# Mixture of experts: two experts at a time, and two neighbouring weight rows in each partition

**Profile.** The page is one execution under the profiler, slowest core; times in us unless marked ns, Lnnn a source line. Parts: engine busy times, 40 slices in busy tenths (PEclk is TensorE's granted clock), DMA queues, the critical chain, the costliest instruction groups (busy, mean ns, idle before and its releaser), DMA issues.

```text
span 1499.6 us, 16322 instructions
## 1 busy us (share of the span) xinstructions
PE 1416.6 (94%) x6562; PEld 542.2 (36%) x6562; DVE 414.1 (28%) x663; ACT 279.0 (19%) x519; POOL 34.2 (2%) x42
## 2 busy tenths in 40 slices
PE   7997788997788999999999999999999999999998
PEld 3476444344442333333333333333333333333332
DVE  1347720134042222223222222222222222222223
ACT  2135233113321111111111111111111111111110
POOL 0012400000000000000000000000000000000000
PEclk9998778998987999999999999999999999999999
DMA  9151078742183999999999999999999999999992
GB/s 346 72 194 39 1 259 338 255 174 90 56 336 143 368 382 394 377 394 397 399 389 385 400 399 401 391 387 397 397 401 400 381 395 390 382 395 384 382 390 85
DMA packets 95533, 470.19 MB, mean 314 GB/s; under 512 B 6401, under 2 KB 6657, under 8 KB 60660
## 3 DMA queue, kind: packets, MB, share of 16 engines
q1 hardware_dynamic: 93812, 463.69, 78.8%
q0 software_dynamic: 1696, 6.14, 1.3%
HBM read 463.94 MB, written 5.88 MB: 313 GB/s over the span
## 4 chain that ended last, share of the span: by engine, by line
PE 90%; DVE 5%; ACT 4%; issue 1%; DMA 0%; SPq 0%; DVEq 0%; ACTq 0%
PE PS L907 30%; PE PS L943 16%; PE PS L887 7%; PE PS L869 6%; PE PS L837 4%; PE PS L363 4%; PE PS L663 3%; PE PS L390 2%; PE PS L917 2%; PE PS L705 2%; PE PS L878 1%; PE PS L623 1%; PE PS L932 1%; PE PS L952 1%; PE PS L717 1%; ACT arena L1681 1%
## 5 line engine op out<-in xcount | busy, mean ns | idle before, releaser
L907 PE MATMUL PS<-ring,arena 128*64 128x512 f32 x1792 | 410.7, 600 | 0.8 <-ACT arena L1779 0.8
L1463 DVE TENSOR_TENSOR X<-X,PS 128x1024 f32<-128x1024 f32 (+1 forms) x99 | 120.3, 1217 | 695.9 <-PE PS L887 695.9
L943 PE MATMUL PS<-ring,arena 128*64 128x512 f32 x1024 | 241.6, 615 | 0.0
L907 PEld LDWEIGHTS PS<-ring,arena 128*64 128x64 f32 x1792 | 120.6, 137 | 276.1 <-issue 276.1
L1791 ACT ACTIVATE arena<-arena 128x512 f32<-128x512 f32 x32 | 20.1, 629 | 553.9 <-DVE arena L1484 553.9
L943 PEld LDWEIGHTS PS<-ring,arena 128*64 128x64 f32 x1024 | 69.7, 140 | 147.4 <-issue 120.9
L887 PE MATMUL PS<-arena 64*128 64x512 f32 x396 | 111.2, 640 | 0.9 <-ACT arena L1799 0.9
L869 PE MATMUL PS<-arena 128*64 128x512 f32 (+1 forms) x396 | 98.1, 613 | 2.9 <-issue 2.9
L837 PE MATMUL PS<-arena 32*64 32x512 f32 x264 | 71.3, 618 | 0.0
L887 PEld LDWEIGHTS PS<-arena 64*128 64x128 f32 x396 | 30.0, 184 | 80.6 <-issue 80.6
L907 PE MATMUL PS<-arena 128*64 128x512 f32 x256 | 57.6, 592 | 0.0
(11 more groups left out here) (323 smaller groups left out, 1083.4 us busy)
## 6 DMA issues: line engine op xcount, KB each, us to landing
ring<-in_w_gate_up SPq DMA_DIRECT2D x112, 2048.0 KB, 11.8
ring<-in_w_down SPq DMA_DIRECT2D x64, 2048.0 KB, 10.0
arena<-in_w_gate_up SPq DMA_DIRECT2D x16, 2048.0 KB, 15.0
ring<-in_w_in SPq DMA_DIRECT2D x6, 2048.0 KB, 17.2
ring<-in_cache_win_k SPq DMA_DIRECT2D x8, 1024.0 KB, 7.1
ring<-in_cache_win_v SPq DMA_DIRECT2D x8, 1024.0 KB, 10.8
ring<-in_w_out SPq DMA_DIRECT2D x2, 2048.0 KB, 13.8
ring<-in_cache_mem_k SPq DMA_DIRECT2D x4, 1024.0 KB, 7.7
```

Source lines behind the costliest of these rows:

```text
L907: last = mm(PS[64 * half:64 * half + 64, nb, :], XT[:, k, :], w[:, k % 2, c:c + 512], start=False, stop=k == KT - 1, tile_position=(0, 64 ...
L943: last = mm(PS[64 * half:64 * half + 64, 5, :], AT[:, k % 4, 64 * (k // 4):64 * (k // 4) + 64], w[:, k % 4, half * 512:(half + 1) * 512], ...
L1463: v.tensor_tensor(x, x, PS[0:n, b:b + 2, :], ALU.add).then_inc(sem("scatter_added"), 1)
```

**Starting point.**

| | before |
|---|---|
| time, median of 3 runs | 1507.58 us (1504.48 to 1508.64) |
| span of the profiled execution | 1499.6 us |
| TensorE matmul busy | 1416.6 us (94%) |
| VectorE busy | 414.1 us (28%) |
| ScalarE busy | 279.0 us (19%) |
| moved by DMA | 470.19 MB, mean 314 GB/s |
| chain of waits that ended last | TensorE 90%, VectorE 5%, ScalarE 4% |

**Reference program.**

```python
tok = h.reshape(n_tok, d)
logits = tok @ w_router + b_router
top_val, top_idx = lax.top_k(logits, TOP_K)
top_w = jax.nn.softmax(top_val, axis=-1)
...
def expert_block(args):
    xe, e = args
    gu = xe @ w_gate_up[e] + b_gate_up[e]      # (rows, 1024) @ (1024, 2048)
    g = jnp.minimum(gu[:, 0::2], SWIGLU_LIMIT)
    u = jnp.clip(gu[:, 1::2], -SWIGLU_LIMIT, SWIGLU_LIMIT)
    act = (u + 1.0) * (g * jax.nn.sigmoid(SWIGLU_ALPHA * g))
    return act @ w_down[e] + b_down[e]         # (rows, 1024) @ (1024, 1024)
...
out = jnp.zeros((n_tok, d), jnp.float32).at[row_tok].add(yb.reshape(n_rows, d) * row_w[:, None])
```

**Change tried.** Two experts form a pair. Gathered rows, activations and results of the two stand side by side, so that 128 rows are filled instead of 64. Gather and scatter use the whole array; in the weight matmuls the two halves of the array hold the two experts. The weights come in chunks of 2 MB, twelve per pair, alternating between the experts, through the same seven buffers; each partition takes two neighbouring rows, so a run is 16 KB for gate/up and 8 KB for down, and the features are brought into that order when rows are kept. The gate/up bias is one step with four groups of 32 rows. The down bias is loaded into the result rows of a first scatter, with the tokens' weights as its matrix, ahead of the loop. Activations are worked in four slices of 256. The sample rows are summed in a separate tile, in four groups of 32 partitions. The core of the diff, new lines (what they replace is in the listing above):

```diff
+        BUFFERS = (4, 5, 0, 1, 2, "spare", 3)
+        CHUNK_AT = (0, 1, 2, 3, 4, 5, 6, 1, 2, 3, 4, 5)
...
+            def weights(c, rows, cols):
+                b = BUFFERS[CHUNK_AT[c]]
+                w = SPARE if b == "spare" else ring[:, b, :]
+                return w.rearrange("p (t n) -> p t n", t=rows)[:, :, 0:cols]
+            def chunk_loaded(it, c):
+                b = BUFFERS[CHUNK_AT[c]]
+                n = it * CHUNK_AT.count(CHUNK_AT[c]) + (1 if c < 7 else 2)
+                if b == "spare":
+                    pe.wait_ge(sem("spare_loaded"), n * 16)
+                else:
+                    pe.wait_ge(sem(f"slot{b}_loaded"), 16 * slot_loads(len(UNITS), b) + n * 16)
             def gather(n):
                 pe.wait_ge(sem("sel_ready"), n + 1)
+                for t in range(2):
                     for half in range(2):
+                        mm(PS[:, 4 + half, :], SEL[:, t].rearrange("p a s -> p (a s)"),
+                           XN[:, t, half * 512:(half + 1) * 512], start=t == 0, stop=False)
+                for half in range(2):
+                    r = slice(32 * half, 32 * half + 32)
+                    last = mm(PS[:, 4 + half, :], SEL[r, 2].rearrange("p a s -> p (a s)"),
+                              XN[r, 2, half * 512:(half + 1) * 512], start=False, stop=True,
+                              tile_position=(32 * half, 0))
                 last.then_inc(sem("gathered"), 1)
             def turn_gathered(n):
+                pe.wait_ge(sem("xg_kept"), 2 * n + 2)
+                for half in range(2):
+                    for c in range(4):
+                        k = 4 * half + c
+                        last = nc.tensor.transpose(PS[:, 4 + half, c * P:(c + 1) * P], XG[:, k * P:(k + 1) * P], ident)
+                    last.then_inc(sem("xg_turned"), 1)
+            def scatter(q, t, banks=(6, 7)):
+                if banks == (6, 7):
+                    pe.wait_ge(sem("scatter_added"), 3 * q + t + 1)
+                if t < 2:
+                    for half in range(2):
+                        last = mm(PS[:, banks[half], :], SW[:, t * P:(t + 1) * P], YB[:, half * 512:(half + 1) * 512],
+                                  start=True, stop=True)
+                else:
+                    for c in range(4):
+                        last = mm(PS[32 * c:32 * c + 32, banks[0], 0:256], SW[:, SEQ:NTOK], YB[:, c * 256:(c + 1) * 256],
+                                  start=True, stop=True, tile_position=(0, 32 * c))
+                last.then_inc(sem("scattered"), 1)
+            def turn_acts(it, c):
+                pe.wait_ge(sem("act_ready"), 4 * it + c + 1)
+                if c >= 2:
+                    pe.wait_ge(sem("at_ready"), 4 * it + c - 1)
+                for t in range(2):
+                    last = nc.tensor.transpose(PS[:, 6 + c % 2, t * P:(t + 1) * P], AC[:, c, t * P:(t + 1) * P], ident)
+                last.then_inc(sem("act_turned"), 1)
+            def down(it, c):
+                if c % 2 == 0:
+                    for a in range(2):
+                        chunk_loaded(it, 8 + c + a)
+                pe.wait_ge(sem("at_ready"), 4 * it + c + 1)
+                for t in range(2):
+                    for half in range(2):
+                        for a in range(2):
+                            w = weights(8 + c // 2 * 2 + a, 4, D)
+                            last = mm(PS[64 * a:64 * a + 64, 4 + half, :], AT[:, 2 * c + t, 64 * a:64 * a + 64],
+                                      w[:, 2 * (c % 2) + t, half * 512:(half + 1) * 512],
+                                      start=c == 0 and t == 0, stop=c == 3 and t == 1, tile_position=(0, 64 * a))
+                if c % 2 == 1:
+                    last.then_inc(sem("weights_used"), 1)
+            def expert_pair(it, q):
+                pe.wait_ge(sem("erow_ready"), it + 1)
+                pe.wait_ge(sem("gu_kept"), 4 * it + 1)
                 for c in range(4):
+                    r = slice(32 * c, 32 * c + 32)
+                    mm(PS[:, c, :], EROW[r].rearrange("p a s -> p (a s)"), BGU[r, :], start=True, stop=False,
+                       tile_position=(32 * c, 0))
+                pe.wait_ge(sem("xt_ready"), 2 * q + 2)
                 for k in range(KT):
                     j = k // 2
+                    if k % 2 == 0:
+                        for a in range(2):
+                            chunk_loaded(it, 2 * j + a)
+                    for c in range(4):
+                        for a in range(2):
+                            w = weights(2 * j + a, 2, 2 * FF)
+                            last = mm(PS[64 * a:64 * a + 64, c, :], XT[:, k, 64 * a:64 * a + 64],
+                                      w[:, k % 2, c * 512:(c + 1) * 512],
+                                      start=False, stop=k == KT - 1, tile_position=(0, 64 * a))
+                    if k % 2 == 1:
+                        last.then_inc(sem("weights_used"), 1)
                     if k == 1:
                         pe.wait_ge(sem("y_rows_ready"), it + 1)
                         pe.wait_ge(sem("sw_ready"), it + 1)
+                        scatter(q, 0)
                     elif k == 3:
+                        scatter(q, 1)
                     elif k == 5:
+                        scatter(q, 2)
                         pe.wait_ge(sem("selw_ready"), it + 1)
                         for t in range(3):
                             n = ROWS[t]
+                            turned = nc.tensor.transpose(PS[:, 7, COL0[t]:COL0[t] + n],
                                                          SELW[0:n, t].rearrange("p a s -> p (a s)"), ident[0:n, 0:n])
                         turned.then_inc(sem("sw_turned"), 1)
+                    elif k == 6:
+                        gather(q + 1)
+                turn_gathered(q + 1)
+                pe.wait_ge(sem("sw_ready"), it + 2)
+                pe.wait_ge(sem("scatter_added"), 3 * q + 4)
+                turn_acts(it, 0)
+                turn_acts(it, 1)
+                pe.wait_ge(sem("xt_ready"), 2 * q + 4)
+                for c in range(4):
+                    down(it, c)
+                    if c < 2:
+                        turn_acts(it, c + 2)
...
             with pe.Fori(0, npass) as r:
                 pe.wait_ge(sem("sw_cleared"), r + 1)
+                gather(r * (NPAIR + 1))
+                turn_gathered(r * (NPAIR + 1))
+                with pe.Fori(0, NPAIR) as h:
+                    expert_pair(r * NPAIR + h, r * (NPAIR + 1) + h)
+                pe.wait_ge(sem("xt_ready"), (r + 1) * (NPAIR + 1) * 2)
+                pe.wait_ge(sem("sw_ready"), r * NPAIR + NPAIR + 1)
+                pe.wait_ge(sem("y_rows_ready"), r * NPAIR + NPAIR + 1)
                 for t in range(3):
+                    scatter(r * (NPAIR + 1) + NPAIR, t, LAST_BANKS[t])
...
+            def select(n, h):
                 if n is not None:
                     dve.wait_ge(sem("gathered"), n)
+                pos = POSM[:, bass.ds(h * 2, 2), :].rearrange("p a t -> p t a")
+                v.tensor_tensor(SEL, bc(bc(cst("iota64"), 1, 2), 1, 3), bc(pos, 3, SLOTS),
                                 ALU.is_equal).then_inc(sem("sel_ready"), 1)
+            def expert_rows(h):
+                v.tensor_copy(EROW, bc(cst("expert")[:, bass.ds(h * 2, 2)], 2, SLOTS)).then_inc(sem("erow_ready"), 1)
...
+                with dve.Fori(0, NPAIR) as h:
+                    it = r * NPAIR + h
+                    q = r * (NPAIR + 1) + h
+                    gw = GW[:, bass.ds(h * 2, 2), :].rearrange("p a t -> p t a")
+                    dve.wait_ge(sem("sw_turned"), it + 1)
+                    dve.wait_ge(sem("sel_ready"), q + 1)
+                    v.tensor_tensor(SELW, SEL, bc(gw, 3, SLOTS), ALU.mult).then_inc(sem("selw_ready"), 1)
+                    dve.wait_ge(sem("selw_ready"), it + 1)
+                    select(q + 1, h + 1)
+                    for t in range(3):
                         dve.wait_ge(sem("scattered"), 3 * q + t + 1)
                         add_scattered(t, 6)
+                        if t == 0:
+                            expert_rows(h + 1)
+                    dve.wait_ge(sem("weights_used"), 6 * it + 4)
+                    def clamp(c):
+                        gu = PS[:, c, :].rearrange("p (f two) -> p f two", two=2)
+                        v.tensor_scalar(G1[:, c], gu[:, :, 0], 7.0, None, ALU.min).then_inc(sem("gate_ready"), 1)
+                        v.tensor_scalar(U1[:, c], gu[:, :, 1], 7.0, -7.0, ALU.min, ALU.max).then_inc(sem("gu_kept"), 1)
+                    def activate(c):
+                        dve.wait_ge(sem("gate_ready"), 4 * it + c + 1)
+                        dve.wait_ge(sem("gu_kept"), 4 * it + c + 2)
+                        v.scalar_tensor_tensor(U1[:, c], U1[:, c], 1.0, G1[:, c], ALU.add,
+                                               ALU.mult).then_inc(sem("up_ready"), 1)
+                        dve.wait_ge(sem("up_ready"), 4 * it + c + 1)
```

(217 more changed lines are left out.)

115 lines of the change are left out of this document (17 added, 98 removed).

**After the run.** The edit saved 4.2% of the run time.

The changed kernel takes 1445.95 us (median of 4 runs, 1438.23 to 1451.59) against 1506.87 us, a ratio of 0.9584 with a 95% interval of 0.9545 to 0.9624: 61 us less. The profiled execution, the fastest of the four, has a span of 1436.3 us, 63.3 us less than the one of before.

The account below looks back on a forecast made before the run. TensorE was taken to bound the kernel before, the transfers the changed one, at 59.4 us per pair. Sixteen pairs saving 4.3 us each give 69 us, less 2 us for set-up and end: 1440 us, range 1405 to 1480 us.

Parts of the forecast that it names:

- TensorE bounds the loop before, not the transfers: Expert loop before the change: TensorE is the bound, 31.8 us per expert without a gap; transfers run close behind.
- Gather, scatter and biases fall from 17.8 to 9.7 us per pair: Around the weight matmuls: scatters 4.1 us, gathers 4.6, one bias step 1.0, no down bias; 8.1 us off 63.7 us.
- A new wait of about 3 us ahead of the down matmuls: After the gate/up matmuls TensorE waits for the first activation slice: about 4 us of work, 1 hidden, 3 us counted.
- TensorE alone: Changed expert loop: TensorE would need about 58.6 us per pair, that is 25.2 MB at 430 GB/s.
- The transfers then bind at about 425 GB/s, 59.4 us for a pair: Changed expert loop: transfers expected to bind at about 425 GB/s, 59.4 us per pair, saving 4.3 us each.
- Longer runs lift the dips: Weight loads: runs of twice the length should lift the 253 to 346 GB/s dips; best slices show little above 430 GB/s.
- Set-up and end give 2 us back: Outside the expert loop: longer set-up and end take 2 us from the 69 us saved.
- The way to a slower result, transfers at 385 GB/s: Weight loads: long runs no faster, rate falls to 385 GB/s, pair 65.4 us, kernel about 1535 us; slower overall: 0.09.

**Why the prediction was right.**

The main cause of the 61 us is TensorE's own instructions around the weight matmuls. With two experts side by side in the array, a pair takes 58.36 us at full clock where two experts took 63.68 us. Over 16 pairs that is 85 us; what lies between 85 and 61 is told below, the slower clock above all. The length of the runs has next to no part in it: with pairs and the old short runs the kernel took 1450.2 us (1446.0 with pairs and long runs), with long runs and single experts 1507.8 us against 1506.4 us. What each of the paired steps gives is read from the trace; no run put a single one of them back.

- **TensorE bounds the loop before, not the transfers: right.** 16 DMA engines were busy in nearly every slice, but TensorE waited for no load; with the runs made long and nothing else changed the engines stood partly idle and the time stayed (ratio 1.0009).
- **Gather, scatter and biases fall from 17.8 to 9.7 us per pair: right, a little short.** After, they take 4.4 us (scatter), 4.7 us (gather) and 1.07 us (bias), 10.2 us. A full-array step on 512 columns takes 0.91 to 0.96 us, where 0.9 was assumed.
- **A new wait of about 3 us ahead of the down matmuls: right.** It is 1.56 and 1.05 us, 2.6 us together. TensorE alone was put at 58.6 us for a pair; it is 58.36 us.
- **The transfers then bind at about 425 GB/s, 59.4 us for a pair: the limit was right, the binding wrong.** (25.2 MB at 425 GB/s are 59.3 us.) With half of the columns of the down matmuls left out a pair still took 58.9 us, at 426 GB/s; that is the limit. But the changed kernel waited 0.9 us in all for loads. Its pairs took 59.65 us on average for another reason.
- **Missing from the sum: the clock.** Behind the two new gaps ahead of the down matmuls the granted clock of TensorE falls to half (1.2 GHz) for 3.4 or 6.8 us, in ten of sixteen pairs; a slice of down matmuls then takes 6.2 us instead of 3.6. From its first bias step to its last down matmul the loop took 956.1 us, 22 us more than 16 times 58.36. The loop before lost 11 us to the clock (1029.5 us from its first gate/up matmul, against 32 times 31.84): it began at half clock, and five stretches of 3.4 us follow, each from the second of the narrow gate/up bias steps (32 rows, 64 columns) or within 0.4 us behind it, with turns (transposes) just ahead and no gap. So a gap is not the only way into such a stretch. With five extra matmuls put into the two gaps the stretches vanish and the kernel takes 1424.3 us instead of 1446.0. The mean pair came out near the forecast of 59.4 us by luck, through a term that the prediction did not have.
- **Longer runs lift the dips: right, and worth little or nothing in this kernel as it stands.** The slices at 253 to 346 GB/s are gone. In a kernel that waits for its loads the long runs give 426 instead of 418 GB/s, and 1413.8 instead of 1431.4 us. The changed kernel hardly waits for loads with either: 0.9 us in all with long runs and 1.6 us with short ones, as its half-clock stretches make its mean pair 59.65 us and 60.56 us in those two traces, longer than the 59.0 and 60.2 us that the two rates need.
- **Set-up and end give 2 us back: a little short, about 3.5 us.** In the profiled executions the loop saves 73.4 us of 85 (the clock takes the rest), it starts 7.7 us later and the end is 2.4 us longer, which leaves 63.3 us. Of the later start, 6.6 us are there already at the last normalization ahead of the router, before and then after in the chain of waits:

```profile
429.18 1.28 DVE arena L1010
```

```profile
435.79 1.28 DVE arena L1037
```

  The granted clock from 340 us to this point was 0.93 before and 0.84 after on average. The change is not needed for that: the kernel before with only its runs made long reached the same step at 437.07 us, at 0.84, and the changed kernel with half of the down columns reached it at 432.27 us, at 0.93. Why one execution gets the lower clock there and another does not stays open.
- **The way to a slower result, transfers at 385 GB/s: did not come.** Even short runs carried 418 GB/s when they were asked to.

**What to carry to other kernels.**

A busy share of the DMA engines near 1 does not say that they are the limit: look whether the engine that consumes the loads waits for them, and where it does not, take work from that engine first. Small matmuls that fill only half of the array are worth pairing, above all the ones around the main product; here they fell from 17.8 to 10.2 us of a pair. Where such a change opens a gap on TensorE, count the clock as well as the gap: in this kernel 2.6 us of waiting in each pair cost some 1.4 us more behind it (22 us over 16 pairs of the profiled execution), and matmuls without use in the gaps took 22 us off the median time.

**What was not expected of the hardware.**

- Two gaps of 1.56 and 1.05 us, with only turns ahead of them and between them, were followed by half the granted clock in ten of sixteen pairs. With the gaps filled (waits of 0.17 and 0.25 us left in the pair shown) the granted clock was 1.00 in every stretch of the loop from 500 us on.
- Transfers that were asked for 395 GB/s looked busy in 97 to 100% of the time with runs of 8 and 4 KB, and the same runs reached 418 GB/s when TensorE waited for them. The packets of the runs that waited for their loads fit the difference to 426 GB/s in its direction: medians of 164 ns for 4 KB, 313 ns for 8 KB and 613 ns for 16 KB, so twice the length costs less than twice the time.
- The Trainium skill, HBM Reference, section Specifications (TRN2), gives about 425 GB/s for a core that streams alone. The trace of the kernel that waited for its long runs agrees with it: 426 GB/s; with short runs it was 418.
